# Output projection as three fp32r products, with w_out and the mixed activations split into high and low halves

**Trace summary.** How to read it: one execution, slowest core, us unless ns; L and a number is a source line. 1 busy time by engine, 2 the same in 40 slices (tenths; PEclk the granted TensorE clock), 3 DMA queues, 4 the chain that set the end, 5 groups by cost and what they waited for, 6 DMA issues and landing times.

```text
span 981.7 us, 11987 instructions
## 1 busy us (share of the span) xinstructions
PE 901.9 (92%) x4295; PEld 667.4 (68%) x4295; DVE 556.4 (57%) x948; ACT 436.9 (45%) x710; POOL 310.5 (32%) x182
## 2 busy tenths in 40 slices
PE   4699999999999999999999997899999999999950
PEld 4477677887778777887775557767766776776620
DVE  4537636493447536463344556457757676765527
ACT  1153544425452445335460121475666567566311
POOL 0325253363548452855633103600000000000066
PEclk9899999999999999999999999899999999999985
DMA  9926255365643454337554609479999999999352
GB/s 295 334 97 199 87 188 187 95 174 165 214 147 110 157 198 164 116 91 246 173 193 178 257 1 336 159 272 371 381 387 384 377 391 381 385 382 351 124 183 99
DMA packets 134065, 221.53 MB, mean 226 GB/s; under 512 B 8736, under 2 KB 70516, under 8 KB 133768
## 3 DMA queue, kind: packets, MB, share of 16 engines
q1 hardware_dynamic: 126968, 195.83, 58.1%
q10 hardware_dynamic: 4752, 16.78, 4.3%
q0 software_dynamic: 2304, 8.39, 2.3%
HBM read 206.01 MB, written 23.15 MB: 233 GB/s over the span
## 4 chain that ended last, share of the span: by engine, by line
PE 63%; DVE 12%; issue 10%; POOL 8%; ACT 3%; SPq 3%; DMA 1%; DVEq 0%; POOLq 0%; ACTq 0%
PE bank L901 11%; PE sc_both L875 6%; PE sc_both L873 6%; PE sc_both L874 6%; PE bank L768 6%; PE bank L620 4%; PE bank L622 4%; PE bank L621 4%; DVE arena L1232 2%; POOL arena L1606 2%; DVE best L1230 2%; POOL wlo L1583 2%; PE bank L712 2%; PE bank L741 1%; PE bank L742 1%
## 5 line engine op out<-in xcount | busy, mean ns | idle before, releaser
L1583 POOL TENSOR_TENSOR wlo<-arena,whi 128x1024 fp32r<-128x1024 f32 x64 | 153.6, 2404 | 231.6 <-ACT whi L958 216.8
L620 PE MATMUL bank<-h_hi,whi 128*128 128x512 f32 x448 | 180.0, 402 | 3.1 <-POOL wlo L1583 2.0
L622 PE MATMUL bank<-h_hi,wlo 128*128 128x512 f32 x448 | 174.9, 390 | 0.0
L621 PE MATMUL bank<-h_lo,whi 128*128 128x512 f32 x448 | 174.7, 390 | 0.0
L901 PE MATMUL bank<-arena,bc 128*128 128x512 f32 x256 | 114.3, 600 | 0.8 <-DVE bc L1495 0.8
L1675 POOL DMA_INDIRECT arena<-y_slots,slot_i x8 | 7.7, 957 | 303.4 <-DMA y_slots<-soft 301.5
L620 PEld LDWEIGHTS bank<-h_hi,whi 128*128 128x128 f32 x448 | 84.2, 188 | 24.6 <-issue 6.5
L875 PE MATMUL sc_both<-w_lo,hs_hi 128*128 128x512 f32 x256 | 100.1, 391 | 0.0
L622 PEld LDWEIGHTS bank<-h_hi,wlo 128*128 128x128 f32 x448 | 84.1, 188 | 18.1
L621 PEld LDWEIGHTS bank<-h_lo,whi 128*128 128x128 f32 x448 | 84.3, 188 | 15.8
L1059 ACT ACTIVATE w_hi_u<-arena 128x1024 fp32r<-128x1024 f32 x64 | 62.5, 1048 | 70.9 <-PE sc_both L875 64.0
(11 more groups left out here) (207 smaller groups left out, 1581.7 us busy)
## 6 DMA issues: line engine op xcount, KB each, us to landing
arena<-in_w_exp_gate SPq DMA_DIRECT2D x16, 2048.0 KB, 10.4
arena<-in_w_exp_up SPq DMA_DIRECT2D x16, 2048.0 KB, 10.1
arena<-in_w_exp_down SPq DMA_DIRECT2D x16, 2048.0 KB, 9.9
arena<-in_w_ada SPq DMA_DIRECT2D x48, 512.0 KB, 5.1
arena<-in_w_merge_gate SPq DMA_DIRECT2D x32, 512.0 KB, 3.8
arena<-in_w_in SPq DMA_DIRECT2D x28, 512.0 KB, 4.4
arena<-row_bias SPq DMA_DIRECT2D x16, 640.0 KB, 5.7
x_slots<-in_x SPq DMA_DIRECT2D x16, 512.0 KB, 5.1
```

What stands on the lines that cost most here:

```text
L620: pe.matmul(ps[:], whi[:, slot, k, :], h_hi[:, k, :], start=(k == 0), stop=False)
L621: pe.matmul(ps[:], whi[:, slot, k, :], h_lo[:, k, :], start=False, stop=False)
L622: mm = pe.matmul(ps[:], wlo[:, slot, k, :], h_hi[:, k, :], start=False, stop=(k == KC - 1))
L1583: pool.tensor_tensor(wlo[:, slot], raw[:, slot], whi[:, slot].bitcast(F32), ALU.subtract).then_inc(lo_r, 1)
```

**Timings so far.**

| | before |
|---|---|
| profiled execution, its own time / span | 983.94 us / 981.7 us |
| PE busy over the span | 901.9 us (92%) |
| DVE / ACT / POOL busy | 556.4 / 436.9 / 310.5 us |
| granted TensorE clock, 524 to 591 us | 1.00 |
| PE busy in 524 to 591 us (67 us) | 65.37 us |
| DMA share, 524 to 591 us | 0.44 |
| DMA share, 591 to 620 us | 0.96, 362 GB/s |
| fp32r matmul in the chain / fp32 pair in the projection | 0.23 us / about 0.86 us |
| rows of experts 0 and 1 read back, issued | 621.41 us |
| first transposes of the expert stage end the wait at | 628.73 us |
| expert stage, 660 to 860 us | PE busy 200.0 of 200 us, DMA share 1.03 |

**Reference program.**

```python
h = x * (1.0 + sc1) + sh1
...
for m, o in enumerate((o_a, o_b, o_c, o_d)):
    gate = jax.nn.sigmoid(h @ w_merge_gate[l, m])
    term = gate * (o.reshape(B, S, MIX_WIDTH) @ w_branch[l, m])
    mixed = term if mixed is None else mixed + term
y = mixed @ w_out[l]                                  # 512x1024 @ 1024x1024
x = _layer_norm(DN_ALPHA * x + g1 * y, ln1_g[l], ln1_b[l])
h2 = x * (1.0 + sc2) + sh2
y2 = _grouped_moe(h2, w_router, b_router, w_exp_gate[l], w_exp_up[l], w_exp_down[l])
x = _layer_norm(DN_ALPHA * x + g2 * y2, ln2_g[l], ln2_b[l])
```

**Change tried.** The w_out buffer of 32 KB a partition gives way to units of two contraction steps by 512 columns (512 KB each, eight units), in areas that are free at the end of mixer 3. ScalarE rounds each unit to fp32r, GpSimd subtracts units 0 to 5 and VectorE units 6 and 7. `mixedT` is split in the same way, high half by ScalarE and low half by VectorE. Each contraction step of the projection becomes three fp32r matmuls. Because more SBUF is occupied, expert 0's gate and up weights are loaded after the projection, and expert 0's down and expert 1's gate weights before its end; the ln2 rows are loaded later on a semaphore of their own.

```diff
-        w_o = part(16, 32).rearrange("p (s k n) -> p s k n", s=2, k=KC)
...
+        wo_at = [kiT_at, arena_at + 32 * 1024]
+        wo_raw = [nc.alloc_sbuf_tensor_at(f"wo_raw{s}", [P, 4, 2, 512], F32, offset=wo_at[s]) for s in range(2)]
+        wo_lo = [nc.alloc_sbuf_tensor_at(f"wo_lo{s}", [P, 4, 2, 512], F32R, offset=wo_at[s]) for s in range(2)]
+        wo_hi_at = [bc_at + 16 * 1024, arena_at + 24 * 1024, arena_at + 16 * 1024, arena_at + 72 * 1024]
+        wo_hi = [nc.alloc_sbuf_tensor_at(f"wo_hi{i}", [P, 2, 2, 512], F32R, offset=wo_hi_at[i]) for i in range(4)]
+        mix_lo = nc.alloc_sbuf_tensor_at("mix_lo", [P, KC, S], F32R, offset=mixed_at)
+        mix_hi = h_lo
...
+            def wo_load(u):
+                half, pair = divmod(u, 4)
+                sp.dma_start(wo_raw[half][:, pair], w_out[:, 2 * pair:2 * pair + 2, 512 * half:512 * half + 512])\
+                  .then_inc(wo_in[u], 16)
...
+                    if not step and j >= 12:
+                        if j == 12:
+                            sp.wait_ge(bias_r, HPM * MIXERS)
+                        wo_load(j - 12)
...
-            sp.dma_start(w_o[:, 0], w_out[:, :, 0:512]).then_inc(out_in[0], 16)
             sp.wait_ge(logits_r, STEPS * MIXERS)
-            sp.dma_start(w_o[:, 1], w_out[:, :, 512:1024]).then_inc(out_in[1], 16)
+            for u in range(4, KC):
+                wo_load(u)
             sp.wait_ge(pj_full, PJ_END)
-            for row, (name, off) in enumerate((("ln1_g", 0), ("ln1_b", 0), ("ln2_g", 0), ("ln2_b", 0))):
-                sp.dma_start(bc[:, 2 + row], a[name][0, off:off + D].partition_broadcast(P)).then_inc(post_in, 16)
+            for row, name in enumerate(("ln1_g", "ln1_b")):
+                sp.dma_start(bc[:, 2 + row], a[name][0].partition_broadcast(P)).then_inc(post_in, 16)
...
+            down_load(0, 0)
+            gate_load(1, 1)
+            sp.wait_ge(pj_full, PJ_END + 8)
             gate_load(0, 0)
             up_load(0, 0)
-            down_load(0, 0)
-            sp.wait_ge(pj_full, PJ_END + 8)
-            gate_load(1, 1)
             up_load(1, 1)
             down_load(1, 1)
+            for row, name in enumerate(("ln2_g", "ln2_b")):
+                sp.dma_start(bc[:, 4 + row], a[name][0].partition_broadcast(P)).then_inc(ln2_in, 16)
             gate_next(0, 2)
...
-                if t == 0:
-                    pe.wait_ge(out_in[half], 16)
                 ps = take(PJ_END + 2 * t + half)
+                token = slice(t * P, t * P + P)
                 for k in range(KC):
-                    mm = pe.matmul(ps[:], mixedT[:, k, t * P:t * P + P], w_o[:, half, k, :],
-                                   start=(k == 0), stop=(k == KC - 1))
+                    if t == 0:
+                        pe.wait_ge(mix_lo_r, k + 1)
+                        if half and k >= 4:
+                            pe.wait_ge(wo_lo_late, k // 2 - 1)
+                        else:
+                            pe.wait_ge(wo_lo_r, 4 * half + k // 2 + 1)
+                    w_hi, w_lo = wo_hi[2 * half + k // 4][:, k // 2 % 2, k % 2, :], wo_lo[half][:, k // 2, k % 2, :]
+                    pe.matmul(ps[:], mix_hi[:, k, token], w_hi, start=(k == 0), stop=False)
+                    pe.matmul(ps[:], mix_lo[:, k, token], w_hi, start=False, stop=False)
+                    mm = pe.matmul(ps[:], mix_hi[:, k, token], w_lo, start=False, stop=(k == KC - 1))
...
+            def wo_high(u):
+                half, pair = divmod(u, 4)
+                act.wait_ge(wo_in[u], 16)
+                act.activation(wo_hi[u // 2][:, u % 2], wo_raw[half][:, pair], ACT.Copy).then_inc(wo_hi_r, 1)
...
+                        if last and q >= 6:
+                            wo_high(q - 6)
                 gate_out(KC - 1)
-                if not last:
+                if last:
+                    wo_high(2)
+                    wo_high(3)
+                else:
                     high(at + CHN, CHN)
                 act.wait_ge(pj_free[0], half + 8)
                 act.wait_ge(pj_free[1], half + 8)
                 for c in range(0, KC, 2):
                     act.activation(gates[:, c:c + 2, :], gates[:, c:c + 2, :], ACT.Sigmoid).then_inc(gates_r, 1)
-                if not last:
+                if last:
+                    for c in range(KC):
+                        act.wait_ge(mixed_r, KC * (MIXERS - 2) + c + 1)
+                        act.activation(mix_hi[:, c, :], mixedT[:, c, :], ACT.Copy).then_inc(mix_hi_r, 1)
+                        if c % 2:
+                            wo_high(4 + c // 2)
...
+            def mix_lower(c):
+                dve.wait_ge(mix_hi_r, c + 1)
+                dve.tensor_tensor(mix_lo[:, c, :], mixedT[:, c, :], mix_hi[:, c, :].bitcast(F32), ALU.subtract).then_inc(mix_lo_r, 1)
...
+                    if n == MIXERS - 1 and c >= 2:
+                        mix_lower(c - 2)
+                if n == MIXERS - 1:
+                    mix_lower(KC - 2)
+                    mix_lower(KC - 1)
...
+            for u in (6, 7):
+                dve.wait_ge(wo_hi_r, u + 1)
+                dve.tensor_tensor(wo_lo[1][:, u - 4], wo_raw[1][:, u - 4], wo_hi[u // 2][:, u % 2].bitcast(F32),
+                                  ALU.subtract).then_inc(wo_lo_late, 1)
...
+            def wo_lower(u):
+                half, pair = divmod(u, 4)
+                pool.wait_ge(wo_hi_r, u + 1)
+                pool.tensor_tensor(wo_lo[half][:, pair], wo_raw[half][:, pair], wo_hi[u // 2][:, u % 2].bitcast(F32),
+                                   ALU.subtract).then_inc(wo_lo_r, 1)
...
+                    if indexer and j >= 14:
+                        wo_lower(j - 14)
...
+            for u in range(2, 6):
+                wo_lower(u)
```

More of the change, by code:

```diff
@@ L154, in build @@
         qiT = bcf[:, 4096:6144].rearrange("p (c n) -> p c n", c=4)
+        kiT_at = -(-nc.sbuf_base // 32) * 32
         kiT = sb("kiT", [P, S])
@@ L244, in build @@
         ada_in = [sem("ada_in0"), sem("ada_in1")]
-        out_in = [sem("out_in0"), sem("out_in1")]
+        wo_in = [sem(f"wo_in{u}") for u in range(KC)]
+        wo_hi_r = sem("wo_hi_r")
+        wo_lo_r = sem("wo_lo_r")
+        wo_lo_late = sem("wo_lo_late")
+        mix_hi_r = sem("mix_hi_r")
+        mix_lo_r = sem("mix_lo_r")
+        ln2_in = sem("ln2_in")
         qi_in = sem("qi_in")
@@ L783, in router @@
                 if t == 0:
-                    pe.wait_ge(post_in, 16 * 8)
+                    pe.wait_ge(post_in, 16 * 6)
                 pe.wait_ge(h2_ready, KC * t + KC)
@@ L1454, in place @@
                 of_chosen(wt, comb, tiles)
-            dve.wait_ge(post_in, 16 * 8)
+            dve.wait_ge(post_in, 16 * 6)
             dve.wait_ge(xres_in, 16)
@@ L1525, in _ @@
                 dve.wait_ge(acc_zero, 1)
+                dve.wait_ge(ln2_in, 32)
                 with dve.Fori(0, E) as e:
@@ L1692, in _ @@
                     gather(y_high, t, 1, y_high_in[t])
+                pool.wait_ge(ln2_in, 32)
                 for t in range(ST):
```

**Forecast.** TensorE was taken to set the time between last mixer and experts. Tiles 1 to 3 give 8.6 us, with tile 0's 1.3 together 9.9; less VectorE's 1.4, net 8.5 us: 977.2 us, range 974 to 982.

**Effect.** Change in run time: +0.29%.

The changed kernel takes 987.65 us (median of 20 runs, 984.43 to 988.76) where the kernel before took 984.58 us in the same rounds: ratio 1.0029, interval 1.0021 to 1.0037. It is slower by 0.3%; 977.2 us had been forecast.

What follows compares the result with a forecast made beforehand.

Steps and rivals of the forecast that it cites:

- Six blocks of tiles 1 to 3 give 8.6 us: Projection, tiles 1 to 3: each block becomes 24 fp32r matmuls, 5.45 us instead of 6.87, giving back 8.6 us.
- TensorE starts the first block earlier: Projection, tile 0: earlier start, then waits for low units; first block ends about as before, second about 1.3 us earlier.
- Low units at 2.4 us each from GpSimd, and VectorE's work at its own pace: Before tile 0: GpSimd makes w_out units 2 to 5 after 525.5 us, ready near 529 to 536 us.
- VectorE gives back 1.4 us after the expert choice: End of projection: the first half of tile 3's residual, 1.4 us, now comes after TensorE's end.
- The moved weight loads are hidden: Before the experts: 4.2 MB more loads land the scatter 2 to 3 us later, hidden behind TensorE's waiting matmuls.
- The strongest way to the other side: Expert stage: moved loads and scatter collide, expert 0 starts later and the stage never catches up, 989 us; slower given 0.04.

Runs made afterwards that it cites:

- the one before it (980.8): First diagonals made early in mixer 3 and 5.2 MB of weight and ln2 loads held until the scatter landed, against the changed kernel: 980.80 us, ratio 0.9957.

**Why the prediction was wrong.**

The forecast was 8.5 us faster; the kernel came out 3 us slower. The main cause: the subtractions that make the low halves put VectorE and GpSimd to work at the same time, and where both read SBUF they do not overlap but take turns. That delays GpSimd's additions that the projection waits for, the eight 128x128 diagonal matrices that VectorE makes for TensorE's first row broadcasts, and the low halves themselves. Tile 0 of the projection, forecast to end at 540.1 us, ended at 550.2; these 10.1 us are most of the 11.5 us between forecast and measured gain. The clearest single run: with GpSimd held by one wait until the eight diagonals were made, they took 1.65 us instead of 8.03, and the kernel 2.2 us less than the changed one. With the diagonals moved away, weight loads held back, half of w_out's low halves left out and the mix split after the gating, the kernel took 974.5 us against 985.3 for the kernel before beside it, with tile 0 done at 540.5 us.

Point by point:

- **Six blocks of tiles 1 to 3 give 8.6 us: right.** A block is 24 matmuls at 0.23 us. From the end of tile 0 (550.2 us) to the take-up of tile 2 (577.5 us) it is 27.3 us, against 32.8 before (541.4 to 574.2): 5.5 us in four blocks, 1.4 us each. All six give 8.3 us: tile 3 ended at about 591.1 us instead of 590.6, though tile 0 had ended 8.8 us late.
- **"TensorE starts the first block earlier": wrong.** An unchanged wait for all eight additions stands ahead of the projection, and those ended at 528.8 us instead of 525.5, so the start moved from 525.63 to 528.93. Of the 3.3 us, 0.5 are a later start behind ScalarE's rounding, 1.2 a wait for a product that stood behind a VectorE subtraction of 1.77 us, and 1.5 the slower pace of the additions beside such subtractions. With VectorE's subtractions after the gating instead of between the gate products the additions ended at 526.06 us.
- **Low units at 2.4 us each from GpSimd, and VectorE's work at its own pace: the step that failed.** Low units 2 to 5 were forecast at 529 to 536 us and the last was ready at 539.1; what TensorE waited for was the diagonals, at 540.2. The durations were taken from stretches where only one of the two read SBUF. Together, a 128x512 subtraction on VectorE took 1.18 instead of 0.69 us, the eight diagonals 8.03 instead of 1.65 us and, with the diagonals moved away, an eight-column addition 2.35 instead of 0.16 us. VectorE operations that read PSUM stayed at 0.68 us.
- **The first row broadcasts: not in the sum, so put at nothing.** TensorE waited 4.0 us for their diagonals and then ran the broadcasts (3.79 instead of 1.79 us) and the next four matmuls at half pace, at a granted clock of 0.50, about 6.8 us in all. Moving the diagonals into an idle time of VectorE brought only 4.6 us, because TensorE then waited 1.7 us for the low units instead.
- **VectorE gives back 1.4 us after the expert choice: right.** The choice ended 13.37 us after tile 2 was taken up, and the last half of tile 3 was taken up 1.4 us after that, at 592.29 us. TensorE had ended it at about 591.1 us, so what was given back is 1.2 us.
- **The moved weight loads are hidden: wrong.** 9.4 MB of loads stood beside the scatter of the tokens instead of 6.3 MB. The last scatter landed 11.1 us after its issue instead of 5.5, where 2 to 3 us more had been forecast and a slack of about 3.6 us was there. The first expert transposes came 4.8 us later than before. Only 1.5 us of this is TensorE's wait for the rows. Tile 3 was taken up 1.7 us late, and forty waiting matmuls before the scatter ran at a lower clock (7.61 instead of 6.34 us). With 5.2 MB of the loads held back until the scatter had landed, it landed in 5.2 us and the kernel took 984.1 us, 0.39% or 3.8 us less than the changed one; where the diagonals had been moved already, holding the loads brought 2.5 us. There TensorE had not waited for the rows at all: what shrank was its gap where it enters the expert branch, from 6.07 to 3.40 us, and the time of the 88 matmuls behind it, from 12.72 to 11.72 us. So the loads cost time in two ways, and the forecast looked at one.
- **The strongest way to the other side, a collision of the loads and the scatter (989 us): half right.** The collision took place, and holding the loads back is worth 2.5 to 3.8 us; the experts did not fall behind afterwards, as their start moved by 4.9 us and the end by 3.9. Taken from the forecast gain of 8.5 us, this loss alone would not have turned the sign.

The "SBUF: two separate sides" section of the Trainium skill's page "SBUF — State Buffer" says that VectorE and GpSimd share one pair of SBUF ports as an exclusive lock held for a whole instruction, for VectorE operations in a two-port mode or with two SBUF inputs. The trace agrees: three of the eight diagonals took about 2.4 us each and the eight-column addition 2.35 us instead of 0.16, each a wait for one whole GpSimd subtraction of about 2.4 us, and products with one operand in PSUM were unaffected at 0.68 us. For the scatter, "Queues, rings and completion order" on the Trainium skill's page "DMA: Bandwidth & Descriptors" says that each DMA engine goes round between the queues that have work; landings of 11.1 us beside the loads and 5.2 us without them do not contradict this, but no run here shows the order of single packets.

What stays open: why the forty waiting matmuls before the scatter ran at a lower clock in the changed kernel's profile and so how much of the 3.8 us the held loads account for, the 1 us that came back in the tail, the share that the taking of turns and the order of VectorE's work each have in the late additions, since one kernel moved both, and the price of GpSimd's four low units alone, since the kernel with zeros in their place (980.1 us, 976.9 to 982.1) could not be told from the one before it (980.8). The 974.5 us kernel leaves out the low halves of half of w_out, which GpSimd would have to make, so it shows no attainable time of the full computation.

**What to carry to other kernels.**

When a change gives VectorE and GpSimd work in the same stretch, take no duration from rows where either ran alone: look for rows where both read SBUF, and add small VectorE operations that TensorE waits for to the sum at the price of one GpSimd instruction each, for as long as GpSimd has such work. Before counting on an earlier start, list every wait that still stands ahead of the work, the unchanged ones too. A load moved into a stretch with a DMA share of 0.96 is not free: work out when the transfer that the next stage waits for will land, and look for gaps of the waiting engine itself that grow under the load.

**What the runs showed of the hardware.**

- VectorE and GpSimd exclude each other by the instruction: GpSimd held back by one wait turned 8.03 us of eight VectorE diagonals into 1.65 us. The delay works both ways: GpSimd's four subtractions took 10.16 us beside the diagonals and 12.19 us when VectorE had a subtraction of the mix, the eight-column addition and two low units of 128x1024 among them.
- TensorE's clock after a wait: having idled for 4.0 us behind the additions, it ran the next matmuls at 0.43 us each for 2.7 us; having idled for 4.0 us behind the diagonals, it ran sixteen broadcasts in 3.79 instead of 1.79 us and four more matmuls slowly. The windows of the kernel after show the granted clock (PE busy, PEld busy, DVE, ACT, POOL, PEclk, DMA share, GB/s); 0.50 is the 1.2 GHz level, 1.00 the 2.4 GHz one:

```profile
532.00:536.00 4.00, 4.00 (x18) 2.89 (x16) 4.00 (x3) 0.00 (x0) 4.00 (x2) 1.00 1.00 409
536.00:540.00 4.00, 0.21 (x1) 0.00 (x0) 4.00 (x7) 0.00 (x0) 3.08 (x2) 0.83 0.09 35
540.00:545.00 5.00, 4.81 (x19) 4.58 (x20) 4.07 (x8) 0.00 (x0) 0.00 (x0) 0.50 0.00 0
```

- TensorE's gap of "issue" where it enters the expert branch depends on the DMA load: 5.73 to 6.07 us with the DMA engines full (the kernels before and after, and the two experiments that left the loads as changed), 3.40 to 3.69 us in the four kernels with the loads held back. That is one reason why holding them brought more than the wait for the rows alone; what TensorE waits for in the gap, the profile does not show.
